# Reordering projection units, VectorE work and a reduction in the hybrid layers of a four-layer block

## The diff under test

The order of the projection's units changes: the two units of Z2 become units 5 and 6 (evicted by ScalarE), and the first two units of the recurrence's input, PC 0 and 1, become units 7 and 8 (evicted by VectorE). TensorE makes the spread of the key norms before unit 5 instead of after it, does unit 8 ahead of the pair product with RH, and multiplies the identity by itself 8 times after unit 8 and 5 times ahead of level 1. VectorE makes RH after the pair AK, the level-1 masks after the pairs BR and KR, and Z2 times Z1 with the first taps before level 1. The sum of Z1 over channels (`z_mm`) stands before the products into bank 3 instead of after them.

```diff
 HY_COLS = [("col", P, HY_PC + P * i) for i in (6, 2, 3)] \
-    + [("col", P, x + P * i) for x in (HY_Z1, HY_PC, HY_Z2) for i in range(2)] \
-    + [("col", P, HY_PC + P * i) for i in (4, 5)] + [("row", 256, HY_VR)] \
+    + [("col", P, x + P * i) for x in (HY_Z1, HY_Z2) for i in range(2)] \
+    + [("col", P, HY_PC + P * i) for i in (0, 1, 4, 5)] + [("row", 256, HY_VR)] \
...
# TensorE
                 u(4)
-                u(5)
                 pe.wait_ge(s["kk_in"], 2 * l + 1)
                 spread(BANK[6], KKR).then_inc(s["kk_mm"], 1)
+                u(5)
                 u(6)
...
+                u(8)
+                pe.wait_ge(s["up_ready"], 3 * l + 3)
+                keep_busy(4, 8)
                 pe.wait_ge(s["row_in"], 5 * l + 4)
                 pairs(BH, RH, 4, True)
-                u(8)
                 pairs(KH, RH, 6, True)
...
+                        if lv == 1 and t == 0:
+                            keep_busy(4, 5)
                         pe.wait_ge(s["lm_ready"], m + 1)
...
                 last.then_inc(s["g_mm"], 1)
+                pe.wait_ge(s["kn_ready"], l + 1)
+                pe.wait_ge(s["zconv_ready"], l + 1)
+                for i in R(2):
+                    last = mm(BANK[7][:, 0:S], ONES[:, :], Z1[:, i, :], start=(i == 0), stop=(i == 1))
+                last.then_inc(s["z_mm"], 1)
                 for h in R(4):
                     ... (products into BANK[3])
-                pe.wait_ge(s["kn_ready"], l + 1)
-                pe.wait_ge(s["zconv_ready"], l + 1)
-                for i in R(2):
-                    last = mm(BANK[7][:, 0:S], ONES[:, :], Z1[:, i, :], start=(i == 0), stop=(i == 1))
-                last.then_inc(s["z_mm"], 1)
                 advance(2)
...
# ScalarE
                 act.wait_ge(s["pads_ready"], l + 1)
+                evict(5, Z2[:, 0, 32:S + 32], ACT.Sigmoid)
                 ahead(c0 + 6)
+                evict(6, Z2[:, 1, 32:S + 32], ACT.Sigmoid)
                 ahead(c0 + 7)
...
-                evict(7, Z2[:, 0, 32:S + 32], ACT.Sigmoid)
                 ahead(c0 + 8)
...
-                evict(8, Z2[:, 1, 32:S + 32], ACT.Sigmoid)
...
# VectorE
                 ahead(c0 + 5)
-                evict(5, PCV[:, 0, :])
                 dve.wait_ge(s["kk_mm"], 3 * l + 2)
...
-                evict(6, PCV[:, 1, :])
+                ahead(c0 + 6)
...
+                ahead(c0 + 7)
                 pair(LT, TRI1, 0)
...
                 V_.tensor_tensor(heads8(XT), heads8(XT), bcast(EYE, 8), ALU.add).then_inc(s["xt0_ready"], 1)
+                evict(7, PCV[:, 0, :])
+                ahead(c0 + 8)
+                pair(AK, TRI1, 2)
+                evict(8, PCV[:, 1, :])
                 link(shifted(CMR, PCV[:, 0:2, :], 0, 2))
                 dve.wait_ge(s["pexp_ready"], 3 * l + 3)
                 V_.tensor_tensor(flat_(RH), flat_(CMR), flat_(PP), ALU.mult).then_inc(s["row_in"], 1)
-                pair(AK, TRI1, 2)
...
-                masked(1, 0)
-                masked(1, 1)
-                pair(BR, UPPER64[:, :], 4)
-                ahead(c0 + 8)
                 for i in R(2):
                     last = V_.scalar_tensor_tensor(RBI[:, i, :], CMR[:, i, :], col(f"rk_r_k{l}", i), KP[:, i, :],
                                                    ALU.mult, ALU.mult)
                 last.then_inc(s["kk_in"], 1)
+                ahead(c0 + 9)
+                pair(BR, UPPER64[:, :], 4)
                 dve.wait_ge(s["kk_in"], 2 * l + 2)
                 pair(KR, UPPER64[:, :], 6)
-                ahead(c0 + 9)
...
+                masked(1, 0)
+                masked(1, 1)
+                link(V_.tensor_tensor(Z2[:, :, 32:S + 32], Z2[:, :, 32:S + 32], Z1[:, :, :], ALU.mult))
+                taps(2)
...
-                    if lv == 1:
-                        dve.wait_ge(s["bank_free"], q0 + 9)
-                        link(V_.tensor_tensor(Z2[:, :, 32:S + 32], Z2[:, :, 32:S + 32], Z1[:, :, :], ALU.mult))
```

## What the kernel has to compute

```python
def rwkv7_time_mix(pc, ...):
    pc = pc + (token_shift(pc) - pc) * mu
    r, k, v, wd, ad, gd = jnp.split(pc, ...)
    ...
    kk = heads(k * k_k)
    kk = kk / jnp.maximum(jnp.sqrt(jnp.sum(kk * kk, axis=-1, keepdims=True)), 1e-12)
    k = k * (1.0 + (a - 1.0) * k_a)
    o = rwkv7_recurrence(rh, heads(decay), kh, vh, -kk, kk * ah)
    o = layer_norm(o, ...)
    o = o + jnp.sum(rh * kh * r_k, axis=-1, keepdims=True) * vh
    return o * g

def hybrid_mix(h, w_in, ...):
    p = h @ w_in
    pa, pb, pc, pd = jnp.split(p, ...)
    ...
    y_c = rwkv7_time_mix(pc, ...)
    z1, z2 = jnp.split(pd, 2, axis=-1)
    zd = causal_depthwise_conv_2(z1 * jax.nn.sigmoid(z2), cm_conv_w) + cm_conv_b   # 31 taps
    y_d = jax.nn.silu(layer_norm(zd, ...))
    return jnp.concatenate([y_a, y_b, y_c, y_d], axis=-1) @ w_out
```

## Where the time went without the edit

| | |
|---|---|
| time, median of 3 | 2535.88 us (2534.49 to 2536.61) |
| profiled execution | 2535.88 us, span 2534.2 us |
| busy in the span | PE 2476.1 us, PEld 2110.1, DVE 2027.9, ACT 1534.1 |
| 348 filler matmuls (L874, 128x128) | 45.8 us busy |
| PE waits in both hybrid layers | L1245 0.4 us, L1386 1.0 us, L1452 1.6 us, two times each |

### One profiled run, no edit

One profiled execution on the slowest core, in us unless ns is written; L12 is line 12 of the kernel. 1 busy time (PEld: TensorE's weight loads), 2 busy tenths in 40 slices (PEclk: granted clock), 3 DMA queues, 4 the chain that ended last, 5 costly groups with the idle time before them and its releaser, 6 DMA issues.

```text
span 2534.2 us, 39606 instructions
## 1 busy us (share of the span) xinstructions
PE 2476.1 (98%) x14338; PEld 2110.1 (83%) x14338; DVE 2027.9 (80%) x2919; ACT 1534.1 (61%) x2127; POOL 67.1 (3%) x152
## 2 busy tenths in 40 slices
PE   9899999899999999999999989999999999999998
PEld 8688887788888888888888878889888888898887
DVE  5577764689899989998999977789877777798776
ACT  5554453477777777777777764463544544544543
POOL 8000000000000000000000000000000000000000
PEclk9999999999999999999999999999999999999999
DMA  7256643399999999999999976643466566433663
GB/s 207 92 160 190 183 134 132 101 364 375 352 359 372 365 359 358 371 371 353 361 372 365 371 216 189 186 124 110 147 197 189 165 195 195 144 102 113 192 195 102
DMA packets 481899, 597.31 MB, mean 236 GB/s; under 512 B 21882, under 2 KB 313154, under 8 KB 481760
## 3 DMA queue, kind: packets, MB, share of 16 engines
q1 hardware_dynamic: 478048, 589.47, 69.7%
q0 software_dynamic: 3712, 6.00, 0.8%
HBM read 594.35 MB, written 1.05 MB: 235 GB/s over the span
## 4 chain that ended last, share of the span: by engine, by line
PE 91%; DVE 5%; ACT 2%; issue 1%; DMA 1%; SPq 0%; ACTq 0%; DVEq 0%
PE bank L812 24%; PE bank L618 16%; PE bank L654 12%; PE bank L838 12%; PE bank L624 8%; PE bank L603 5%; PE bank L600 2%; PE bank L1452 1%; PE bank L981 1%; PE bank L823 1%; PE bank L1150 1%; DVE wlo_ring L2096 1%; PE bank L874 1%; PE bank L759 1%; PE bank L634 0%
## 5 line engine op out<-in xcount | busy, mean ns | idle before, releaser
L2096 DVE TENSOR_TENSOR wlo_ring<-raw_ring,whi_ring 128x1024 fp32r<-128x1024 f32 (+1 forms) x1122 | 1328.7, 1220 | 127.3 <-ACT whi_ring L1502 109.1
L1502 ACT CAST whi_ring<-raw_ring 128x1024 fp32r<-128x1024 f32 (+1 forms) x1122 | 1143.0, 1052 | 164.8 <-DMA raw_ring<-in_od_exp_w_dram 150.3
L618 PE MATMUL bank<-x,whi_ring 128*128 128x512 f32 x1720 | 428.3, 391 | 0.0
L618 PEld LDWEIGHTS bank<-x,whi_ring 128*128 128x128 f32 x1720 | 315.6, 188 | 60.7
L624 PEld LDWEIGHTS bank<-x,wlo_ring 128*128 128x128 f32 x1720 | 220.8, 191 | 8.4
L624 PE MATMUL bank<-x,wlo_ring 128*128 128x256 f32 x1720 | 223.5, 283 | 0.0
L1566 ACT COPY arena<-bank 128x256 f32<-128x256 f32 x110 | 40.9, 372 | 283.9 <-PE bank L624 283.9
L603 PE MATMUL bank<-x,whi_ring 128*128 128x256 f32 (+2 forms) x1024 | 193.8, 290 | 0.9 <-DVE x L2166 0.9
L812 PE MATMUL bank<-whi_ring,xg0hi 128*128 128x512 f32 x448 | 177.7, 397 | 0.8 <-issue 0.8
L812 PE MATMUL bank<-whi_ring,xg1hi 128*128 128x512 f32 x448 | 177.2, 396 | 0.0
L812 PE MATMUL bank<-whi_ring,xg0lo 128*128 128x512 f32 x448 | 174.9, 390 | 0.0
(11 more groups left out here) (514 smaller groups left out, 3446.9 us busy)
## 6 DMA issues: line engine op xcount, KB each, us to landing
raw_ring<-in_od_exp_w_dram SPq DMA_DIRECT2D x672, 512.0 KB, 5.4
raw_ring<-in_ffn_w_gate_dram SPq DMA_DIRECT2D x88, 512.0 KB, 4.0
raw_ring<-in_ffn_w_up_dram SPq DMA_DIRECT2D x88, 512.0 KB, 4.9
raw_ring<-in_ffn_w_down_dram SPq DMA_DIRECT2D x88, 512.0 KB, 3.5
raw_ring<-in_ev_ffn_w_dram SPq DMA_DIRECT2D x66, 512.0 KB, 3.9
raw_ring<-in_w_in_dram SPq DMA_DIRECT2D x42, 512.0 KB, 4.0
raw_ring<-in_od_w_in_dram SPq DMA_DIRECT2D x24, 512.0 KB, 3.8
raw_ring<-in_ev_w_in_dram SPq DMA_DIRECT2D x20, 512.0 KB, 6.4
```

Of the source, the lines that this page charges most:

```text
L618: mm_ = mm(bank[:, :], wh[:, kt, :], X2[:, kt, :, :].rearrange("p a n -> p (a n)"), start=(start and kt == 0), stop=(stop and kt == KT - 1 ...
L1502: nc.scalar.copy(WHI[:, slot, 0:n], RAW[:, slot, 0:n]).then_inc(s["hi_ready"], 1)
L2096: V_.tensor_tensor(WLO[:, slot, 0:n], RAW[:, slot, 0:n], WHI[:, slot, 0:n].bitcast(F32), ALU.subtract)\
```

## Measured

Slower: a run takes 0.89% more time than it did.

The changed kernel takes 2556.0 us (median, 2553.12 to 2557.77) against 2535.88 us: 20.1 us longer, ratio 1.0089 with a 95% interval of 1.0068 to 1.0108. The profiled execution took 2554.85 us, span 2553.1 us.

A forecast was written before the change was run, and what follows sets the result against it. TensorE was taken to bound the stretch; 1.4 + 1.3 + 1.9 + 1.05 + 0.85 + 1.0 - 0.5 - 0.8 = 6.2 us a layer, 12.4 us for two, gave 2548.3 us, range 2541.5 to 2554.

The forecast's parts named there:

- TensorE bounds the stretch, and little could be recovered: Around the first hybrid layer's inverse: TensorE busy 99.32 of 100 us at full clock, so almost no waits to recover.
- The spread moved ahead of unit 5 waits 1.5 us for the root chain, less an old wait of 0.2: At the spread after unit 4: unit ends near 1693.7, root chain near 1695.2; 1.3 us a layer counted.
- Fillers at 0.11 us each, 1.4 us a layer: 13 added filler matmuls a layer, taken at 0.11 us each beside short products: about 1.4 us a layer.
- The waits for RH, for the second whole pair product and for level 1, 5.2 us with the fillers: First pair product to level 1: waits of 1.9 us, 1.05 us and 0.85 us (mask 0.6, T1 0.25), fillers 1.4 us.
- The sum over Z1 waits 1.0 us, net 0.5 with an old wait that goes: Layer's end: 2.2 us wait for taps, 1 left after TensorE's 1.2 us extra shift; 0.5 us second-state-step wait goes.
- 0.8 us may be won at the output projection: At the output projection after the recurrence: some of its 0.8 us wait may go; 0.8 subtracted in the sum.
- The way to the other side, that only the fillers are paid and the time stays: VectorE ahead at every handover; fillers cost 2.8 us, less 2 us at the ends: 2537 us; within 0.2% given 0.11.

## Afterwards

### Why the prediction was right on the direction and too small

**Main cause.** The change puts work on VectorE that TensorE needs soon behind other work, and TensorE had no idle time to lose. It waits for VectorE at four new places in each hybrid layer. At the upper clock a layer became 8.2 us longer, 16.3 us for two: 5.2 between the first pair product and level 1 of the inverse, 1.83 at the sum over Z1, 1.06 at the spread of the key norms, 0.1 elsewhere. Another 4.4 us of the profiled execution is TensorE's clock, which fell to its lower level behind these waits. Together 20.7 us, against 20.1 us measured between the medians (2535.88 and 2556.0); the forecast was 2548.3 us, with 2541.5 to 2554 as its range.

VectorE's order is the largest single part. Put alone into a kernel that had only the two TensorE moves (the spread ahead of unit 5, the sum over Z1 ahead of the products into bank 3), it made both layers 17.9 us longer (272.01 to 289.89 us). Waits of 3.7 us for RH and 1.2 us for the level-1 masks are 10 us of that, and most of the rest is the low clock behind waits. RH was late because a weight split, which first waited 1.39 us for ScalarE, and the pair AK had been put in front of it. The rest of the change wins part of that back: unit 8 ahead of the product with RH, 5.2 us (289.89 to 284.73), and the fillers (the identity multiplied by itself), 4.2 us (284.73 to 280.58). The new order of the units costs 4.8 us on top (to 285.39), of which 2.1 are at the upper clock. With it RH needs unit 8, which TensorE makes just before the product with RH: VectorE stood idle for 2.56 us until unit 8 was done, and then took 2.8 us to evict, shift and multiply.

**TensorE bounds the stretch, and little could be recovered: right.** The fastest of all variants measured was still 7.3 us slower in the layers than the kernel before.

**The spread moved ahead of unit 5 waits 1.5 us for the root chain, less an old wait of 0.2: right, a little large.** It waited 1.3 us and the stretch grew by 1.06 us.

**Fillers at 0.11 us each, 1.4 us a layer: wrong, and it did not matter.** 13 multiplications are 26 rows of the profile, since an fp32 product counts as two; at 0.107 to 0.12 us a row they take 2.8 us or more. But a filler stands inside a wait that VectorE ends. Eight of them filled 1.95 us and left a wait of 1.10 where the forecast had 0.9 and 1.9: the sum of 2.8 us was set by eviction, shift and product, 0.42 + 0.69 + 0.88 + 0.69 us plus handovers. Without the fillers the wait was 2.9 us, close to the forecast, and the kernel was slower: 2564.98 us.

**The waits for RH, for the second whole pair product and for level 1, 5.2 us with the fillers: right, in part by luck.** The stretch grew by 5.2 us. The wait for RH had the right mechanism. The second wait, forecast at 1.05 us, was 0.82, and level 1, forecast to wait 0.6 us behind its five fillers, did not wait at all: these were ten rows, which take 1.38 us at the upper clock, and 1.1 us was the whole wait without them. Fillers too long and waits too short cancelled in the sum.

**The sum over Z1 waits 1.0 us, net 0.5 with an old wait that goes: wrong, the first missed term.** The old wait of 0.5 us did go. The step that failed is the claim that TensorE would by then be shifted 1.2 us more than VectorE. Both were shifted by 7.4 us: the last tap ended at 1774.7 and then at 1782.1 us, and the first state step began at 1771.20 and then at 1778.57. The distance of 2.2 us that the trace of before shows between the new place and the last tap came back whole, as a wait of 2.1 us. The waits point to why VectorE had no lead: between level 1 and that tap it waited 4.4 us for chunks that ScalarE rounds, in place of 2.2 us before, and ScalarE rounds them behind copies of banks for which it waits for TensorE, so a late TensorE makes VectorE late. Net cost 1.83 us a layer, not 0.5. With this move alone put back, the stretch fell from 10.63 to 8.81 us in both layers.

**0.8 us may be won at the output projection: wrong, the second missed term.** The forecast said "some" and took off all of it. The wait is still 0.8 us, for the low part of Z1 (L3004, 128x512). Moving the sum over Z1 ahead did not help, for VectorE scales Z1 (L3020) only after the root chain of the recurrence's norm (from L3017 on), which waits for TensorE's products, and then waits 2.77 us for ScalarE:

```profile
1797.57 0.17 DVE L3017 COPY arena<-bank 128x8 f32<-128x8 f32 x1 [0.45 <-PE bank L1438]
1799.86 0.68 DVE L3020 TENSOR_TENSOR arena<-arena,bank 128x512 f32<-128x512 f32 x1
1803.31 1.22 DVE L2099 TENSOR_TENSOR wlo_ring<-raw_ring,whi_ring 128x1024 fp32r<-128x1024 f32 x1 [2.77 <-ACT whi_ring L1505]
1804.45 0.68 DVE L3004 TENSOR_TENSOR x<-arena,x 128x512 fp32r<-128x512 f32 x1
1805.29 0.70 PE L1455 MATMUL bank<-whi_ring,x 128*128 128x512 f32 x2 [0.78 <-DVE x L3004]
```

These two terms are 2.1 us a layer, 4.3 for two.

**The clock was left out: the third.** The forecast took every duration at the upper level. In the profiled execution the granted clock fell to 0.50 in the first layer behind the waits of 1.10 and 0.82 us, and in the second behind the one of 2.1 us, 4.4 us in all. With filler put into all four waits, 26 more multiplications a layer, the clock stayed at 1.00 and both layers together took 281.90 us in place of 285.39; the kernel took 2551.41 us, ratio 1.0062 in place of 1.0089, with intervals that overlap (1.0038 to 1.0086 and 1.0068 to 1.0108). The Trainium skill's page "TensorE: Matmul & The Clock Gate", section "What's actually happening", has two levels, half and full, and activity as what lifts the clock to the full one; this trace agrees, with 0.50 and 1.00 in its windows. The same page of the Trainium skill, section "A second HAM failure mode: psum-queue depth-cycling", tells of a bf16 kernel cycling through PSUM banks, whose frequent small idle gaps between groups of matmuls make the clock swing. The waits here, none above 2.14 us in the kernel after, are small idle gaps between groups too, but VectorE makes them; that the cause is the same is not shown. What is not settled is which wait brings a fall: with the same 1.10 and 0.82 us the clock fell in the first layer of the changed kernel and not in its second, nor in either layer of the kernel with the sum over Z1 put back. With the wait of 2.1 us, which six of the measured kernels have in both layers, it fell in six of the twelve cases, and in neither layer of the kernel with only the spread and the sum over Z1 moved. So the 4.4 us belong to one execution and could have come out smaller or larger. Every fall within the hybrid layers came behind the waits that the change or a part of it makes, and neither of the two traces without these waits (before, and with filler in all of them) had one.

In the sum: 12.4 forecast, 4.3 for the two terms at the end of the layer, 4.4 for the clock, less 0.5 at the spread (1.06 us in place of 1.3, twice), is 20.6 us.

**The way to the other side, that only the fillers are paid and the time stays: did not come.** It needed VectorE to be ahead at every handover; it was late at four.

### What to carry to other kernels

Where one engine has no idle time, cost a reordering handover by handover: when does the producer finish, when does the consumer arrive, and what cover lies between. Assume that a delay shifts both engines alike unless one is shown to have slack of its own, so that a distance read in the old trace returns whole as a wait. Add a term for the clock once waits of a microsecond or two appear on TensorE, and judge a filler by whether it stands inside a wait: there it is almost free, and can be worth more than it takes.

### What the runs showed of the hardware

- A 128x128 fp32 product (identity by identity) shows as two matmul rows, about 0.12 us a row at the upper clock (16 rows in 1.95 us) and 0.25 us at the lower (10 rows in 2.50 us).
- TensorE's clock fell in one layer behind waits of only 1.1 and 0.8 us some 1.7 us apart, and held behind the same two waits in three other layers. A wait of 2.1 us brought a fall in six of twelve layers; a fall there made the stretch 1.5 to 1.6 us longer in five of the six (12.12 to 12.21 us against 10.63). With all fillers removed and waits of 2.9 and 1.1 us it was low for about 10 us in the first layer and 14 us in the second.
- Fillers that follow a fall run at the lower clock as well: the ten rows ahead of level 1 took 2.50 us in the changed kernel and 1.38 us where the clock had held.
